# A trunk layer on 8 cores: x on the weights' queue, u one unit later, three of four convolution parts inside attention

### What is the reference?

```python
def trunk_layer(x, mod, ...):
    u = rmsnorm(x, ln_pre[0]) * (1.0 + sc) + sh
    x = x + 0.5 * gt * rmsnorm(swiglu(u, f1u, f1d), ln_post[0])
    u = rmsnorm(x, ln_pre[1]) * (1.0 + sc) + sh          # sh, sc, gt from silu(cond) @ w_mod + b_mod
    mix_out, k, v = mixer(u, ...)
    x = x + gt * rmsnorm(mix_out, ln_post[1])
    u = rmsnorm(x, ln_pre[2]) * (1.0 + sc) + sh
    x = x + 0.5 * gt * rmsnorm(swiglu(u, f2u, f2d), ln_post[2])

def mixer(u, w_in, conv_w, lam_qk, subln_g, w_o, lambda_init, ctx_k, ctx_v):
    q, k, v, bg, cg, xc = split(u @ w_in)                # q, k get axial rope for latent tokens
    o = diff_attention(q, k_all, v_all, lam)             # (softmax 0 - lam * softmax 1) @ v, 4 heads
    o = rmsnorm(o, subln_g) * (1.0 - lambda_init)
    conv_out = bg * short_conv(cg * xc, conv_w)          # 3 taps along the tokens, 512 channels
    return concatenate([o, conv_out]) @ w_o, k, v
```

### Which lines change?

It has these parts:
1. x comes over GpSimd's queue: both halves of block 0 first, then pieces 0 to 4, then block 1, pieces 5 and 6, block 2. The weights wait for nothing. The memsets of `ones` and of the constants stand ahead of the pieces.
2. In `qkv`, u of block 1 is made one unit later (after unit `idx`, column `idx - 1`), and so are x and its squares of block 2; its norm columns on TensorE come two units later. One Q tile instead of two; the rope addition of q is one instruction of 128 partitions, and the two fills with zeros are gone.
3. `NJ0` is 1, so three convolution parts are inside attention; `PARTS` is 4 + 4 products for 512 columns and 8 for 256. `cv_end` is the step after the last part. A turn holds the tasks back for three steps instead of two.
4. A step of block 2 takes both key tiles: 4 score products of 256 columns, one exponential of 1024, 8 value products. 104 steps become 100, and the table now goes on to step 108.
5. Closing a unit is split in `close` and `close2`, at other steps, with buffers of its own for the two sizes; VectorE's order within a step is copy, turn copy, a convolution item, `close2`, `close`.
6. The factors 1/1024 and 1/128 of the norms go into constants (`epso`, `gpre32`, the gains). The exponential of lambda is made before attention.

The core of the diff:

```diff
-NJ0 = 2
-PARTS = ([3, 3, 2], [4, 4])
+NJ0 = 1
+PARTS = ([4, 4], [8])
...
-            for ci in range(12 if b < 2 else 2):
+            for ci in range(12 if b < 2 else 1):
...
+        close_at = {ends[un] + (0 if un == LAST else 2): un for un, (b, h) in enumerate(aunits)}
+        norm_at = {n + (1 if un == LAST else 6 if aunits[un][0] == 2 else 3): un for n, un in close_at.items()}
+        close2_at = {n + (0 if un == LAST else 1): un for n, un in norm_at.items()}
+        turn_due = {un: ends[un] + (13 if b == 2 else 11) for un, (b, h) in enumerate(aunits)}
...
-                n += 2
+                n += 3
...
-                cv_end[n - 1] = u_
+                cv_end[n] = u_
...
-            for c in range(8):
-                e.dma_start(out=xT[:, c, 0:512], in_=xT_d[c, :, 0:512]).then_inc(d_x[0][c], 16)
             e.dma_start(out=lamS.rearrange("p a b -> p (a b)"), in_=lam_d).then_inc(d_lam, 16)
-            e.wait_ge(d_ring[4], 16)
-            for b in (1, 2):
-                lo, hi = BLK[b]
-                for g in range(2):
-                    e.dma_start(out=xT[:, 4 * g:4 * g + 4, lo:hi],
-                                in_=xT_d[4 * g:4 * g + 4, :, lo:hi].rearrange("c p t -> p c t")).then_inc(d_x[b][g], 16)
...
-            e.wait_ge(d_x[0][3], 16)
-            for n in range(4):
+            load_x(0, 0)
+            load_x(0, 1)
...
+            for n in range(5):
                 load(*PIECES[n])
...
+            load_x(1, 0)
+            load_x(1, 1)
+            load(*PIECES[5])
+            load(*PIECES[6])
+            load_x(2, 0)
+            load_x(2, 1)
...
-                if w == 0:
-                    for m in range(2):
-                        r0 = 64 * m
...
+                e.tensor_tensor(out=(QT, KT)[w][:, h, lo:hi], in0=cost[idx % 2], in1=sint[idx % 2],
+                                op=ALU.add).then_inc(PO.sem, PO("rope", idx))
...
-            e.memset(QT[0][64:128, :, :], 0.0).then_inc(PO.sem, PO("qz", 0))
...
-                            if b == 0:
-                                u_of(1, 1, [idx])
-                            if 8 <= idx < 12:
-                                sqx_of(1, 2, idx - 8, idx - 7)
...
+                            if 1 <= idx <= 7:
+                                u_of(1, 1, [idx - 1])
+                            if idx == 7:
+                                u_of(1, 1, [7])
+                            if 9 <= idx < 13:
+                                sqx_of(1, 2, idx - 9, idx - 8)
...
-                            if b == 1 and idx == 11:
+                            if b == 1 and idx == 13:
                                 pre(1, 2, 0, 4)
-                            if b == 1 and idx == 13:
+                            if b == 1 and idx == 15:
                                 pre(1, 2, 4, 8)
...
-                    if idx in (7, 8, 9, 10):
-                        x_of(0, 2, [2 * idx - 14, 2 * idx - 13], ycF)
...
+                    if 8 <= idx < 12:
+                        x_of(0, 2, [2 * idx - 16, 2 * idx - 15], ycF)
+                flush(15)
+                xn_of(1, 2, range(8))
...
-                    if todo and n not in close_at:
+                    if todo:
...
+                    if n in close2_at:
+                        close2(close2_at[n])
+                    if n in close_at:
+                        close(close_at[n])
```

More of the change, by code:

```diff
@@ L289, in _build @@
                     n += 1
-                cv_end[n - 1] = u_
+                cv_end[n] = u_
                 n += 1
-            elif mods and not (wait_turns and turn_due[wait_turns[0]] <= n + 4):
+            elif mods and not (turns and turn_due[turns[0]] <= n + 4):
                 for i in mods:
@@ L641, in emit_s @@
                     e.wait_ge(AC.sem, AC["exp", n - 2])
-                for m in range(2):
-                    dst = bank(2 * (n % 2) + m, NB[b])
-                    lo, hi = BLK[b]
-                    r0 = 64 * m
-                    mm = e.matmul(dst, lhsT=KT[r0:r0 + 64, h, kc0:kc0 + 128], rhs=QT[m][r0:r0 + 64, h, lo:hi], start=True, stop=True,
-                                  skip_group_check=True)
+                lo, hi = BLK[b]
+                for cc in range(1 if b < 2 else 2):
+                    for m in range(2):
+                        r0 = 64 * m
+                        mm = e.matmul(bank(2 * (n % 2) + m, NB[b], 256 * cc),
+                                      lhsT=KT[r0:r0 + 64, h, kc0 + 128 * cc:kc0 + 128 * cc + 128], rhs=QT[r0:r0 + 64, h, lo:hi],
+                                      start=True, stop=True, skip_group_check=True)
                 mm.then_inc(MM.sem, MM("s", n))
@@ L786, in up @@
                             rn_of(s, nb)
-                            if s == 0 and nb == 1:
-                                e.wait_ge(DV.sem, DV["lp"])
-                                e.activation(out=le, in_=lp, func=AF.Exp).then_inc(AC.sem, AC("le"))
                         if q % 6 == 4:
@@ L925, in conv @@
                 e.wait_ge(PO.sem, PO["rope", 15])
+                e.activation(out=le, in_=lp, func=AF.Exp).then_inc(AC.sem, AC("le"))
                 for j in range(NJ0):
@@ L982, in attention @@
                     e.wait_ge(d_kout[i], 16 * 6)
-                for n in range(NT2):
+                for n in range(NT3):
                     if n < NS:
@@ L987, in attention @@
                         conv_evac(cv_end[n])
-                    if n in anorm_at:
-                        norm(anorm_at[n])
-                for n in range(NT2, NS + 20):
-                    if n in anorm_at:
-                        norm(anorm_at[n])
+                    if n in norm_at:
+                        norm(norm_at[n])
             e.wait_ge(d_cst, 16)
```

191 lines of the change are left out of this document (83 added, 108 removed).

### What did one profiled run look like?

How to read it: one execution, slowest core, us unless ns; L and a number is a source line. 1 busy time by engine, 2 the same in 40 slices (tenths; PEclk the granted TensorE clock), 3 DMA queues, 4 the chain that set the end, 5 groups by cost and what they waited for, 6 DMA issues and landing times.

```text
span 1028.4 us, 16111 instructions; the slowest of 8 cores (1020.4 to 1028.4 us)
## 1 busy us (share of the span) xinstructions
PE 890.0 (87%) x5732; PEld 478.0 (46%) x5732; DVE 344.2 (33%) x635; ACT 435.0 (42%) x748; POOL 74.6 (7%) x96
## 2 busy tenths in 40 slices
PE   1267999999999988878887778697899999999995
PEld 0122555555544563343544445344346555554455
DVE  2003312122103245744265564533652222210306
ACT  3125511111124655663676787668651111112332
POOL 1100000100000024533000001000000000000000
PEclk9988999999999999988999999999999999999998
DMA  9991088885810188116401003804007752451103
GB/s 174 168 209 38 16 134 126 133 131 94 142 28 1 43 133 154 72 48 130 79 2 33 10 2 65 142 1 65 18 1 123 124 82 36 77 91 24 60 23 123
DMA packets 21821, 81.15 MB, mean 79 GB/s; under 512 B 4336, under 2 KB 7792, under 8 KB 14960
## 3 DMA queue, kind: packets, MB, share of 16 engines
q0 software_dynamic: 11136, 62.98, 37.7%
q1 hardware_dynamic: 10608, 17.13, 5.0%
HBM read 132.60 MB, written 10.49 MB: 139 GB/s over the span
## 4 chain that ended last, share of the span: by engine, by line
PE 70%; ACT 10%; DMA 7%; issue 6%; DVE 6%; ACTq 0%; DVEq 0%; POOL 0%; SPq 0%; POOLq 0%
PE ps L494 20%; PE ps L447 16%; PE ps L455 16%; DMA xTs<-xT 4%; DMA ring<-up 3%; PE ps L658 3%; PE ps L619 3%; PE ps L565 3%; PE ps L631 2%; ACT R L970 2%; ACT R L767 2%; PE ps L646 2%; DVE SC L1060 1%; PE ps L586 1%; PE ps L428 1%
## 5 line engine op out<-in xcount | busy, mean ns | idle before, releaser
L494 PE MATMUL ps<-R,ring 128*128 128x512 bf16 (+1 forms) x1248 | 238.0, 346 | 0.0
L447 PE MATMUL ps<-R,ring 128*128 128x512 bf16 (+1 forms) x1056 | 218.9, 348 | 12.3 <-ACT R L767 6.9
L455 PE MATMUL ps<-R,ring 128*128 128x512 bf16 (+1 forms) x1056 | 214.6, 347 | 0.0
L776 ACT ACTIVATE SC<-ps 128x512 f32<-128x512 f32 (+1 forms) x132 | 69.4, 526 | 279.3 <-PE ps L447 275.4
L1067 DVE TENSOR_TENSOR R<-ps,SC 128x512 bf16<-128x512 f32 (+1 forms) x132 | 79.5, 602 | 295.6 <-PE ps L455 259.5
L494 PEld LDWEIGHTS ps<-R,ring 128*128 128x128 bf16 x1248 | 122.3, 98 | 104.7 <-issue 3.5
L447 PEld LDWEIGHTS ps<-R,ring 128*128 128x128 bf16 x1056 | 103.4, 99 | 104.5 <-issue 22.8
L455 PEld LDWEIGHTS ps<-R,ring 128*128 128x128 bf16 x1056 | 103.8, 98 | 88.8 <-issue 3.6
L805 ACT ACTIVATE SC<-ps 128x512 bf16<-128x512 f32 (+1 forms) x72 | 37.9, 527 | 138.1 <-PE ps L494 117.7
L1042 DVE TENSOR_TENSOR SC<-R,SC 128x512 f32<-128x512 f32 (+1 forms) x72 | 43.4, 621 | 145.3 <-ACT SC L735 141.1
L658 PE MATMUL ps<-R 128*128 128x129 bf16 x800 | 63.9, 220 | 30.8 <-ACT R L970 15.5
(11 more groups left out here) (116 smaller groups left out, 598.1 us busy)
## 6 DMA issues: line engine op xcount, KB each, us to landing
ring<-up POOLq DMA_DIRECT2D x22, 1024.0 KB, 16.3
ring<-wmod POOLq DMA_DIRECT2D x18, 1024.0 KB, 12.6
ring<-dn POOLq DMA_DIRECT2D x8, 1408.0 KB, 12.4
yT<-xTs SPq DMA_DIRECT2D x16, 256.0 KB, 2.0
ring<-wc POOLq DMA_DIRECT2D x4, 768.0 KB, 17.9
vout<-R SPq DMA_DIRECT2D x10, 256.0 KB, 2.0
xTs<-xT SPq DMA_DIRECT2D x8, 256.0 KB, 6.3
xTs<-xT SPq DMA_DIRECT2D x2, 1024.0 KB, 26.4
```

What stands on the lines that cost most here:

```text
L447: mm = e.matmul(bank(q % 3, NB[b]), lhsT=w[:, k, 128 * mm_:128 * mm_ + 128], rhs=uB[b][:, k, :], start=(k == 0), stop=(k == 7))
L455: mm = e.matmul(bank(3 + q % 3, NB[b]), lhsT=w[:, k, 256 + 128 * mm_:256 + 128 * mm_ + 128], rhs=uB[b][:, k, :], start=(k == 0), stop=(k = ...
L494: mm = e.matmul(bank(g % 3, NB[b]), lhsT=w[:, k, col:col + 128], rhs=rhs[b][:, k, :], start=(k == 0), stop=(k == nk - 1))
L776: e.activation(out=sil[:, q % 2, 0:NB[b]], in_=bank(q % 3, NB[b]), func=AF.Silu).then_inc(AC.sem, AC("silu", s, q))
```

### What were the times without the change?

| what | value |
|---|---|
| runs | 1029.02, 1029.63, 1121.89 us, median 1029.63 |
| profiled execution | 1029.93 us |
| its span, slowest core | 1028.4 us (the eight: 1020.4 to 1028.4) |
| granted clock of the cores | 0.953 to 0.974 |
| TensorE busy | 890.0 us, 87% |
| ScalarE, VectorE, GpSimd busy | 435.0, 344.2, 74.6 us |
| DMA | 81.15 MB, 79 GB/s mean |

### Did it help?

The edit saved 2.9% of the run time.

The changed kernel takes 999.66 us (median of 4 runs) against 1029.64 us for the kernel before beside it on the same chip: ratio 0.971, 95% interval 0.969 to 0.973. The forecast was 999.0. The spans of the eight cores in the profiled execution are 988.0 to 999.1 us. What follows is core 3, the slowest.

The account below looks back on a forecast made before the run. DMA bytes were taken to bound the start, TensorE the last 355 us, waits between engines part of the rest. Terms -12.5 - 5.5 - 13 - 14.5 + 15 = -30.5 took 1029.6 to 999 us; 8 in 10: 984 to 1019.

Parts of the forecast that it names:

- Start: Up to block 1's last norm columns: x on the weights' queue in order of need saves 12.5 us, bounds 2 to 16.
- Query/key/value stage: Making u of block 1 and block 2's norm columns later removes waits: -5.5 us, bounds -9 and 0.
- A quarter of the 15 left: Query/key/value stage: of 15 us beyond TensorE's own products, 3.6 was put down to ScalarE's wait for u.
- block 2's shift: Query/key/value stage: later norm columns remove two waits for squares (2.9 us); later u of block 2 costs 1.
- GpSimd's halves at nothing: Query/key/value stage: rope additions in one piece instead of two halves are not on TensorE's path, so no gain.
- Convolution: Ahead of attention: half of 25.9 us of products goes, -13 us, moved into attention rather than saved.
- Attention: Later evacuation removes the stall behind each last piece: 144.5 us against 159, -14.5, bounds -25 and +8.
- the free steps and the changes of head: Within attention: 30 steps without a piece or one just before, at 1.25 us each, and 4 us for head changes.
- Rival (c): VectorE becomes attention's pace, 3 us later at each of 11 head changes: 33 us back, 1032 us; chance 0.08.
- Seam: Between attention and output projection: wo's first half is requested only after the last convolution unit, +15 us, bounds +9 and +20.
- (a): Attention keeps its stalls because of evacuation or closing of a head, not the order: 22 us, 1021 us; chance 0.12.
- (b): Start gains little, since x on the weights' queue delays the up pieces equally: 10.5 us, 1010 us; chance 0.18.

Follow-up runs that it names:

- start_old: Changed kernel with the old loading of x (block 0 on SyncE's queue, blocks 1 and 2 behind the first up piece): ratio 0.984 to the kernel before.
- x0_sync: Changed kernel with only x of block 0 moved to SyncE's queue, as two transfers not held back: ratio 0.973 to the kernel before.
- u_old: Changed kernel with u of block 1 again made directly behind the evacuation of the same unit: ratio 0.977 to the kernel before.
- x_old: Changed kernel with x, squares and norm columns of block 2 back at their old units: ratio 0.974 to the kernel before.
- evac_same: Changed kernel with ScalarE evacuating a convolution unit in the step of its last products again: ratio 0.991 to the kernel before, attention 171.5 us.
- evac_later: Kernel before with only the evacuation made one step later: ratio 0.984 to the kernel before, attention 147.8 us.
- nj_four: Changed kernel with all four convolution parts ahead of attention: 1005.0 us on cores 0 to 3, against 994.8 for the change; attention 135.6 us.
- nj_two: Changed kernel with two convolution parts ahead of attention again: ratio 0.960 to the kernel before, 991.8 us, seam 12.8 us.
- close_late: Changed kernel with the last head's closing one step later, behind the previous head's turn copy: 990.0 us on cores 0 to 3, against 994.8 for the change.
- turn_two: Changed kernel with turns holding tasks back for two steps instead of three: ratio 0.959 to the kernel before, attention 157.2 us, seam 13.0 us.

### Why was the prediction right or wrong?

The time was met in part by luck: two terms were mis-sized in opposite directions, the query/key/value stage by 4.1 us one way and attention by 4.5 the other.

- **Start, right** (-12.5, measured -12.6; -11.4 by the medians of the cores). start_old shows the cause. The rate and the order of the landings came out (up's second piece at 59.0), and so did the half clock behind the wait. By the figures of the Trainium skill's page "DMA: Bandwidth & Descriptors" (section "Specifications") the estimate would have been -12.1, which the run doesn't tell from -12.5. The same page of the Trainium skill calls SyncE's and ScalarE's queues generally the faster ones (section "Issuing engine by pattern"). The trace of x0_sync doesn't agree for this place: x of block 0 came later over SyncE, 39.3 us for its second half, with the pieces moving beside it.
- **Query/key/value stage: the term of -5.5 was too small**, and -9.6 lies outside its bound of -9. "A quarter of the 15 left", 3.6 us for u's wait, was the step that failed: u_old gives 7.5 on the slowest core and 5.4 by the medians. A wait of ScalarE that stands between the evacuation of a unit and its next work reached TensorE here by a half or more (5.4 to 7.5 of the 10.6 that went); the quarter was no more than a guess. For block 2's shift I had 2.9 gained and 1 lost; x_old gives 3.3 net (2.4 by the medians). GpSimd's halves at nothing: nothing clear of the spread (1.4 by the medians).
- **Convolution, right** (-13, measured -13.5).
- **Attention: the term of -14.5 was too large**, by 4.5. The mechanism is shown (evac_same, evac_later): the 26 steps behind a piece take 25.6 us (forecast 26.0), added up over the 99 distances between the 100 starts of value products from 465.24 to 614.1. The term that was mis-sized is what the free steps and the changes of head cost: 30 at 1.25 and 4 for the heads made 41.5. Measured, the 30 steps without either take 44.4 us, and another 3.5 us stand in the steps with a piece: 43 of them take 78.8 instead of 43 x 1.75 = 75.3, all of it in five steps of 2.07 to 2.90. nj_four shows that a bare step is 1.37 and that ScalarE sets it; the other part lies in the turns, where TensorE waits for a copy at VectorE and at half clock (3.2 us from 499.40 to 502.61 at a change of head, beside the 1.17 for eight value products that take 0.62 at full clock). There the waits for VectorE's copies are 1.31 and 0.69, 2.0 together at one change of head, over the 1.5 that the prediction had named as a sign of being wrong. Rival (c) had the place right and not the size. And the term mixed two things: evac_later and nj_two show that the evacuation's order is worth 14 us by itself, and that the third part takes 3 to 4 of them back.
- **First scores to first value products, +1.3, was not in the sum**, and belongs to the convolution ahead of it. On this core and two others the convolution ran in 14.6 to 14.7 us and TensorE then waited; on the other five it took 15.5 to 15.9 and the gap stayed at 1.9. Both stretches together are 17.7 against 30.1 (medians), -12.4. Here TensorE's second scores wait 1.55 us for ScalarE, which still evacuates three units of the convolution that has just ended:

```profile
463.99 0.39 PE L634 MATMUL ps<-R 64*128 64x512 bf16 x2 [1.55 <-ACT SC L914]
```

- **Seam, right in sum** (+15, measured +15.8) **and not in its parts.** On core 3 the copy came at 6.4 us after the last value products (6.6 forecast), but wo landed at 20.8 us (17.5 to 19; the eight cores have 17.2 to 20.9, median 18.6): 11.9 us from its issue at 623.7 instead of 8.5 to 10, with the other half and three up pieces requested behind it. The fit of the Trainium skill's page "DMA: Bandwidth & Descriptors" (section "Anatomy of one DMA") gives an estimate of 6.8 us for the bytes read, which is further off still. Twice 1.7 us for half clock was forecast; the groups behind the first two ran at full clock (1.89 for eight). On this core the two misses nearly cancel. close_late shows the order on VectorE as the cause of some 4 us of it, turn_two and nj_two the length of the list as the cause of all.
- **Rivals.** (a) had the price right and the cause wrong: with the old order evac_same takes 1021.1 us of span, as (a) forecast, but it is the order, which (a) ruled out, that brings the stalls back. (b) fell with start_old.

### What carries over to other kernels?

Where two engines hand work to each other in steps, look at the order inside a step before its sum of busy times: an evacuation put ahead of the next exponential, in the step that makes its data, cost 0.85 us a unit, 22 us in all, and one place later nothing. That one entry, alone in the old kernel, gives more over these stretches than the whole rebuilding of attention, so try the smallest edit that the mechanism asks for by itself first. Where a list of side work is packed into a longer loop, check where its last entry falls and what takes over its buffer: here it ran 9 steps over the end and gave back 16 us, and one step fewer for each turn made the kernel some 9 us faster. Before moving work under a loop, ask which engine has room there: the third part cost attention as much as it had cost ahead of it. A wait of an engine that is not the bound is priced by undoing it alone; the share that reaches the bound was not read off the trace here, it was guessed.

### What did the runs show of the chip?

- Two transfers of x on SyncE's queue, given at the same time as the pieces on GpSimd's, went beside them: the first half was there after 12.4 us, the second after 39.3. One queue in the order of need gave both in time for the products at 14.49.
- A piece cast on the way landed after 8.5 us alone, and on core 3 after 11.9 us with four more pieces requested behind it (issues at 623.68 and 625.46 to 628.02).
- The granted clock can fall inside attention, where TensorE is busy 90% of the time: half clock from 502 to 509 us behind two waits of 1.31 and 0.69. The mean there is 0.96 to 0.98 on the eight cores after and 0.94 to 1.00 before, so no loss by the change is shown. With more and evenly spread waits (evac_same) it was 1.00 on seven of eight cores, here on core 3:

```profile
465.08:636.60 171.52, 131.21 (x1245) 77.50 (x1244) 89.68 (x178) 126.68 (x178) 1.06 (x2) 1.00 0.11 20
```

Why the longer, even waits keep the clock and the two short ones don't is open.
